# Holding back the first weight and input transfers on SyncE's queue, and moving the masks and sinks ahead, in an eight-core decoder trunk

## The chip, the cores and the metric

The kernel runs on one Trainium2 chip, the same program on each of its eight cores, with no transfer between cores. The metric is the device time of the slowest core in microseconds (us). Before the change it is 327.53 us, the median of three runs from 327.21 to 327.55 us.

## What is computed

Two layers of a decoder are run for a prompt of 1024 tokens (with 16 learned meta tokens ahead of it) and for eight samples of four tokens. Layer 0 mixes a short gated convolution and sliding-window attention; layer 1 mixes trailing averages; each layer ends in a squared-ReLU MLP. The beginning, around which the change lies, is a norm and one projection:

```
h = rmsnorm(x, norm_mix[0])
z = h @ w_in_even[0]                       # 1024 -> 2304 columns
xa, gc, gb, q, k, v = split(z)             # conv input, two gates, queries, keys, values
q, k = rmsnorm per head                    # 8 and 2 heads of 64
yb = attention(q, k, v, window 128, sinks) # scores + mask, softmax with a sink
x = x + concat(conv(xa, gc, gb), yb) @ w_out_even[0]
x = x + square(relu(rmsnorm(x) @ w_up[0])) @ w_down[0]
...                                        # layer 1, likewise
```

All of it is in 32-bit floats; the outputs are the new x of prompt and samples and the rolled caches and states.

## The kernel before, in words

Each core takes 128 prompt tokens with the 128 + 16 tokens ahead of them that the window and the pooling need, and one sample. Activations stand with channels on the 128 partitions: eight tiles of 128 channels by 276 tokens (`xT`, called residual in the profile; `acts` is x times the norm's gain).

All weights come as one stream of 128x128 tiles. Eight tiles are a block (512 KB), two blocks a chunk (1 MB). `w_raw` holds ten chunks. TensorE (`pe`) goes through the blocks in order and raises `block_done` at the last product of each (`product`, L405). Blocks 0 to 3 make k, v and two of the query tiles for all eight channel tiles (`first_products`): block b uses channel tiles 2b and 2b + 1, and its first half is all that k and v need, its second half goes to the queries. Blocks 4 and 5 make the other query tiles, 6 to 17 the convolution's columns; the products of norm, scores and softmax are put between blocks: the mean of squares of the norm after block 3 (L423), the scores after blocks 8 and 9, the transposes of the probabilities after blocks 12 and 13.

Before its first product TensorE does 33 products on a constant tile (L658). ScalarE scales the even channel tiles of x (L737), VectorE the odd ones (L1266), each pair as soon as it has landed.

The order of the loads is written out by hand on SyncE (`sp`). It asks for the first half of block 0 (`first_half(0)`, L335), the parameters (27 KB), the first pair of channel tiles of x (276 KB, L342), the second half of block 0, the second pair of x (L346), and so on up to half block 7, thirteen transfers, one behind the other with no wait between them. Each has a semaphore of its own: `half_in[0..7]` for the half blocks of 256 KB, `x_in[0..3]` for the pairs of x, `params_in`. Then blocks 4 and 5 go out, each when a further block is done (L331), the constants (L350), and the chunks from 3 on (L365), where chunk c waits for block c to have been done while the ten slots are first filled. Small loads stand between chunks: the old convolution state and the key and value caches ahead of chunk 5, the masks (266 KB) and the sinks (5 KB in rows of 40 bytes) ahead of chunk 6 (L353, L354), the pooling state ahead of chunk 7.

VectorE waits for the sinks and the masks in `softmax_max`, before it adds the mask to the first scores (L998, L1003). Nothing else reads them earlier. TensorE waits for each half block (`wait_raw`, `first_products`), for the scaled tiles of x, and for each chunk.

Of the kernel before, what the change touches and what calls it, by code (L numbers as in the profile page):

```python
# [91 lines left out]
G_ALL = 54  # L92
# [45 lines left out]
def trunk_program(nc, ins, outs):  # L138
    with ExitStack() as ctx:
        def sem(name):  # L140
            return ctx.enter_context(nc.semaphore(name))
# [3 lines left out]
        def place(name, shape, dtype=F32, at=None):  # L145
            size = 2 if dtype == BF16 else 4
            for s in shape[1:]:
                size *= s
            if at is None:
                at = where[0]  # L150
                where[0] = (at + size + 31) // 32 * 32
                assert where[0] <= nc.sbuf_usable_end, (name, where[0])
            return nc.alloc_sbuf_tensor_at(name, shape, dtype, offset=at)
# [3 lines left out]
        xT = place("residual", [P, KC, NX])  # L157
# [14 lines left out]
        prm = place("params", [P, G_ALL + 2])  # L172
# [64 lines left out]
        x_in = [sem(f"x_in{i}") for i in range(4)]  # L237
        half_in = [sem(f"half_in{i}") for i in range(2 * B_FIRST)]
        first_in = {b: sem(f"first_in{b}") for b in range(B_FIRST, CB * C_FIRST)}
        raw_in = [sem(f"raw_in{i}") for i in range(RAW_SLOTS)]  # L240
        const_in, masks_in, params_in, sinks_in = sem("const_in"), sem("masks_in"), sem("params_in"), sem("sinks_in")
# [42 lines left out]
        def raw_block(b):  # L284
            return w_raw[:, (b // CB) % RAW_SLOTS, (b % CB) * BW:(b % CB + 1) * BW]
# [39 lines left out]
        @block.sync  # L325
        def _(sp):

            stream = ins["stream"]

            def first_block(b):  # L330
                sp.dma_start(raw_block(b), stream[b // CB, :, b % CB * BW:(b % CB + 1) * BW]).then_inc(first_in[b], 16)  # L331

            def first_half(i):
                b, cols = i // 2, slice(BW // 2 * (i % 2), BW // 2 * (i % 2 + 1))
                sp.dma_start(raw_block(b)[:, cols], stream[b // CB, :, b % CB * BW:(b % CB + 1) * BW][:, cols])\  # L335
                    .then_inc(half_in[i], 16)

            for i in range(4):
                first_half(2 * i)
                if i == 0:  # L340
                    sp.dma_start(prm[:, 0:G_ALL], ins["params"]).then_inc(params_in, 16)
                    sp.dma_start(xT[:, 0:2, :], ins["x_cols"][:, 0:2, :]).then_inc(x_in[0], 16)  # L342
                first_half(2 * i + 1)
                if i < 3:
                    k = slice(2 * i + 2, 2 * i + 4)
                    sp.dma_start(xT[:, k, :], ins["x_cols"][:, k, :]).then_inc(x_in[i + 1], 16)  # L346
            for b in range(B_FIRST, CB * C_FIRST):
                sp.wait_ge(block_done, b - B_FIRST + 1)
                first_block(b)
            sp.dma_start(const[:, :], ins["const"]).then_inc(const_in, 16)  # L350
            for c in range(C_FIRST, CHUNKS):
                if c == 6:
                    sp.dma_start(masks[:, :], ins["masks"]).then_inc(masks_in, 16)  # L353
                    sp.dma_start(sinks[:, :], ins["sinks"]).then_inc(sinks_in, 16)  # L354
                if c == 5:
                    sp.dma_start(conv_old[:, :, :], ins["conv_state"]).then_inc(conv_state_in, 16)
                    sp.dma_start(k_cache[:, :], ins["k_cache"]).then_inc(caches_in, 16)
                    sp.dma_start(v_cache[:, :], ins["v_cache"]).then_inc(caches_in, 16)
                if c == 7:
                    sp.dma_start(pool_old[:, :, :], ins["pool_state"]).then_inc(pool_state_in, 16)  # L360
                if c < RAW_SLOTS:
                    sp.wait_ge(block_done, c)
                else:
                    sp.wait_ge(block_done, CB * (c - RAW_SLOTS + 1))
                sp.dma_start(w_raw[:, c % RAW_SLOTS, :], stream[c]).then_inc(raw_in[c % RAW_SLOTS], 16)  # L365


            for k, n in ((0, 2), (2, 2), (4, 2), (6, 1), (7, 1)):
                sp.wait_ge(y_ready, k + n)
                sp.dma_start(outs["y_cols"][:, k:k + n, :], xT[:, k:k + n, C_OWN:C_FAR]).then_inc(y_stored, 16)  # L370
            sp.wait_ge(y_stored, 80)
# [1082 lines left out]
```

## Time and profile before

| | us |
|---|---|
| median of three runs | 327.53 |
| the profiled execution | 327.6 |
| its span on the slowest core, first to last instruction | 325.8 |
| span of the fastest core | 323.9 |
| TensorE busy on the slowest core | 320.6 (98%) |
| loads and stores of one core | 84.87 MB, mean 261 GB/s |

The span is what the trace shows of a core; the rest of the profiled execution's time, 1.8 us, lies around it. Matmuls are pipelined, so the busy share of TensorE says only that it seldom waited. Times in the trace are counted from the core's first instruction. A SyncE row gives the time and length of an issue, not of the transfer; the time from the issue to the landing stands in the view of the DMA issues.

### The profile page before, as it was taken

To read this page: it belongs to the slowest core of one execution; us is meant where nothing else is said; L and a number is where in the kernel's file an instruction comes from. 1 tells how busy PE (TensorE), PEld (TensorE's weight loads), DVE (VectorE), ACT (ScalarE), POOL (GpSimd) and SP (SyncE) were. 2 spreads that over 40 slices of the span, in tenths; PEclk is the share of its full clock that TensorE was granted. 3 is DMA by queue.
4 is the path that set the end of the run, shared out by engine and by line. 5 is a ranking of instruction groups with operands and counts; after the bars stand their busy time and mean duration, and the time that the engine had idled before them with its cause. 6 is when DMAs were issued, how large, how long until landed. Compare 5 with 4: busy or idle time off the path is not lost.

```text
span 325.8 us, 5881 instructions; the slowest of 8 cores (323.9 to 325.8 us)
## 1 busy us (share of the span) xinstructions
PE 320.6 (98%) x2537; PEld 303.4 (93%) x2537; DVE 96.0 (29%) x244; ACT 78.7 (24%) x206; POOL 6.3 (2%) x19
## 2 busy tenths in 40 slices
PE   7999999999999999999999999999999999999997
PEld 5889897999999999975859999999999999999996
DVE  1322795311212222477733111773111110000000
ACT  2425262011212222466724111523111110000000
POOL 1000300100000000000000000000000000000000
PEclk9999999999999999999999999999999999999999
DMA  6999999997999999980698999997888889881000
GB/s 166 258 282 302 333 289 323 347 131 194 333 328 335 347 337 345 339 302 8 200 318 257 318 330 347 338 320 286 273 299 307 276 282 305 321 271 41 0 25 10
DMA packets 15370, 84.87 MB, mean 261 GB/s; under 512 B 2304, under 2 KB 3728, under 8 KB 5744
## 3 DMA queue, kind: packets, MB, share of 16 engines
q1 hardware_dynamic: 15072, 84.10, 80.9%
q0 software_dynamic: 272, 0.39, 0.4%
q8 instruction: 20, 0.33, 0.4%
q14 instruction: 6, 0.05, 0.1%
HBM read 83.72 MB, written 0.93 MB: 260 GB/s over the span
## 4 chain that ended last, share of the span: by engine, by line
PE 94%; DMA 3%; SPq 2%; issue 0%; DVE 0%
PE acc L405 81%; DMA w_raw<-in_stream 3%; PE acc L606 2%; PE acc L608 2%; PE acc L607 2%; PE acc L617 2%; SPq L335 1%; PE acc L486 1%; PE acc L526 1%; PE acc L512 1%; SPq L346 0%; PE acc L539 0%; PE acc L472 0%; PE acc L423 0%; PE acc L627 0%; PE acc L504 0%
## 5 line engine op out<-in xcount | busy, mean ns | idle before, releaser
L405 PE MATMUL acc<-acts,w_raw 128*128 128x147 f32 (+4 forms) x1312 | 164.7, 287 | 1.3 <-ACT acts L737 0.8
L405 PEld LDWEIGHTS acc<-acts,w_raw 128*128 128x128 f32 x1312 | 161.1, 190 | 5.1 <-issue 2.6
L405 PEld LDWEIGHTS acc<-hidden,w_raw 128*128 128x128 f32 x768 | 89.8, 191 | 0.8 <-issue 0.8
L405 PE MATMUL acc<-hidden,w_raw 128*128 128x132 f32 (+1 forms) x768 | 90.2, 281 | 0.0
L1143 DVE TENSOR_TENSOR w_lo<-w_raw,w_hi 128x512 fp32r<-128x512 f32 x32 | 21.3, 691 | 6.3 <-ACT w_hi L922 6.2
L912 ACT ACTIVATE hidden<-s_sb 128x294 f32<-128x294 f32 (+1 forms) x32 | 13.6, 427 | 36.7 <-DVE s_sb L1190 36.1
L922 ACT ACTIVATE w_hi<-w_raw 128x512 fp32r<-128x512 f32 x32 | 19.6, 629 | 5.1 <-PE acc L608 4.2
L1129 DVE TENSOR_SCALAR s_sb<-acc 128x294 f32<-128x294 f32 x16 | 7.4, 465 | 41.8 <-PE acc L405 41.8
L1349 DVE TENSOR_TENSOR residual<-residual,acc 128x132 f32<-128x132 f32 x8 | 2.3, 293 | 54.8 <-PE acc L405 54.8
L911 ACT ACTIVATE h_hi<-s_sb 128x256 fp32r<-128x256 f32 x16 | 6.7, 416 | 48.9 <-DVE s_sb L1129 48.9
L1190 DVE SCALAR_TENSOR_TENSOR s_sb<-acc,rs 128x264 f32<-128x264 f32 x14 | 6.1, 434 | 36.0 <-PE acc L405 35.9
L405 PE MATMUL acc<-mix,w_raw 128*128 128x147 f32 x128 | 16.2, 289 | 0.0
L405 PEld LDWEIGHTS acc<-mix,w_raw 128*128 128x128 f32 x128 | 16.1, 190 | 0.0
L737 ACT ACTIVATE acts<-residual,params 128x147 f32<-128x147 f32 (+2 forms) x20 | 7.8, 428 | 34.1 <-DVE residual L1102 18.2
L606 PE MATMUL acc<-w_hi,h_hi 128*128 128x512 f32 x32 | 12.9, 403 | 0.1
L608 PE MATMUL acc<-w_lo,h_hi 128*128 128x512 f32 x32 | 12.5, 391 | 0.0
L607 PE MATMUL acc<-w_hi,h_lo 128*128 128x512 f32 x32 | 12.5, 390 | 0.0
L606 PEld LDWEIGHTS acc<-w_hi,h_hi 128*128 128x128 f32 x32 | 6.0, 188 | 2.7 <-issue 1.6
L617 PE MATMUL acc<-w_raw,hidden 128*32 128x512 f32 x64 | 7.3, 595 | 0.0
L608 PEld LDWEIGHTS acc<-w_lo,h_hi 128*128 128x128 f32 x32 | 6.0, 188 | 1.3
L658 PE MATMUL acc<-busy 128*128 128x256 bf16 x33 | 5.7, 355 | 1.5 <-DVE busy L1243 1.5
L607 PEld LDWEIGHTS acc<-w_hi,h_lo 128*128 128x128 f32 x32 | 6.0, 188 | 1.1
(155 smaller groups left out, 150.0 us busy)
## 6 DMA issues: line engine op xcount, KB each, us to landing
w_raw<-in_stream SPq DMA_DIRECT2D x75, 1024.0 KB, 12.3
w_raw<-in_stream SPq DMA_DIRECT2D x8, 256.0 KB, 8.4
residual<-in_x_cols SPq DMA_DIRECT2D x4, 276.0 KB, 7.4
w_raw<-in_stream SPq DMA_DIRECT2D x2, 512.0 KB, 7.3
out_y_cols<-residual SPq DMA_DIRECT2D x3, 132.0 KB, 2.3
masks<-in_masks SPq DMA_DIRECT2D x1, 266.0 KB, 10.5
out_y_cols<-residual SPq DMA_DIRECT2D x2, 66.0 KB, 1.6
const<-in_const SPq DMA_DIRECT2D x1, 128.0 KB, 6.5
```

Of the source, the lines that this page charges most:

```text
L405: ins_ = nc.tensor.matmul(acc[:, bank, c0:c0 + n], w, x, start=first, stop=last)
L606: nc.tensor.matmul(own, h_hi[:, k, :], w_hi[:, k % SPLITS, :], start=k == 0, stop=False)
L607: nc.tensor.matmul(own, h_lo[:, k, :], w_hi[:, k % SPLITS, :], start=False, stop=False)
L608: nc.tensor.matmul(own, h_hi[:, k, :], w_lo[:, k % SPLITS, :], start=False, stop=k == NFF - 1)\
L617: ins_ = nc.tensor.matmul(acc[LAST * g:LAST * (g + 1), 6, :], hid[:, k, N_L0 - LAST:N_L0], raw, start=k0 == 0, stop=k0 == NFF - 4)
L737: return nc.scalar.activation(acts[:, k, c0:c0 + width], xT[:, k, c0:c0 + width], ACT.Copy, scale=gain(col + k))
L911: nc.scalar.activation(h_hi[:, 2 * p:2 * p + 2, :], s_sb[:, p % 2, :, 0:P], ACT.Square).then_inc(h_high, 1)
L912: nc.scalar.activation(hid[:, 2 * p:2 * p + 2, 0:n], s_sb[:, (h0 + p) % 2, :, 0:n], ACT.Square)\
L922: nc.scalar.activation(w_hi[:, k % SPLITS, :], raw_block(b)[:, 4 * P * (k % 2):4 * P * (k % 2 + 1)], ACT.Copy)\
L1129: nc.vector.tensor_scalar(s_sb[:, (h0 + p) % 2, :, 0:n], pair_out(PAIR_BANKS[pair0 + p], n), 0.0, None, ALU.max)\
L1143: nc.vector.tensor_tensor(w_lo[:, k % SPLITS, :], raw_block(b)[:, 4 * P * (k % 2):4 * P * (k % 2 + 1)], w_hi[:, k % SPLITS, :].bitcast(F32 ...
L1190: nc.vector.scalar_tensor_tensor(out=s, in0=out, scalar=0.0, in1=scale, op0=ALU.max, op1=ALU.mult)\
```

## The change

SyncE asks for the first five transfers at once (half block 0, parameters, x pair 0, half block 1, x pair 1). Each of the eight others is asked for only when a certain earlier one has landed, so that, parameters aside, four are under way. The order of the thirteen stays as it was. The loads of the masks and the sinks move from ahead of chunk 6 to ahead of chunk 4.

```diff
-            for i in range(4):
-                first_half(2 * i)
-                if i == 0:
-                    sp.dma_start(prm[:, 0:G_ALL], ins["params"]).then_inc(params_in, 16)
-                    sp.dma_start(xT[:, 0:2, :], ins["x_cols"][:, 0:2, :]).then_inc(x_in[0], 16)
-                first_half(2 * i + 1)
-                if i < 3:
-                    k = slice(2 * i + 2, 2 * i + 4)
-                    sp.dma_start(xT[:, k, :], ins["x_cols"][:, k, :]).then_inc(x_in[i + 1], 16)
+            def x_pair(i):
+                k = slice(2 * i, 2 * i + 2)
+                sp.dma_start(xT[:, k, :], ins["x_cols"][:, k, :]).then_inc(x_in[i], 16)
+
+            first_half(0)
+            sp.dma_start(prm[:, 0:G_ALL], ins["params"]).then_inc(params_in, 16)
+            x_pair(0)
+            first_half(1)
+            x_pair(1)
+            sp.wait_ge(half_in[0], 16)
+            first_half(2)
+            sp.wait_ge(x_in[0], 16)
+            first_half(3)
+            sp.wait_ge(half_in[1], 16)
+            x_pair(2)
+            sp.wait_ge(x_in[1], 16)
+            first_half(4)
+            sp.wait_ge(half_in[2], 16)
+            first_half(5)
+            sp.wait_ge(half_in[3], 16)
+            x_pair(3)
+            sp.wait_ge(x_in[2], 16)
+            first_half(6)
+            sp.wait_ge(half_in[4], 16)
+            first_half(7)
...
             for c in range(C_FIRST, CHUNKS):
-                if c == 6:
+                if c == 4:
                     sp.dma_start(masks[:, :], ins["masks"]).then_inc(masks_in, 16)
                     sp.dma_start(sinks[:, :], ins["sinks"]).then_inc(sinks_in, 16)
```

## Rows read from the trace of the kernel before

**Rows 1.** The cores: span and mean granted TensorE clock of each.
```profile
core 0: 325.8 us, clock 1.000
core 1: 324.9 us, clock 1.000
core 2: 325.8 us, clock 1.000
...
core 4: 323.9 us, clock 1.000
core 5: 325.7 us, clock 1.000
```

**Rows 2.** The chain of waits in order of time, core 0: start, length, what.
```profile
6.92 10.41 DMA w_raw<-in_stream
```

**Rows 3.** TensorE in order of time, core 0: start, length, group, idle before it.
```profile
7.96 8.97 PE L405 MATMUL acc<-acts,w_raw 128*128 128x276 f32 x48 [0.81 <-ACT acts L737]
17.38 3.13 PE L405 MATMUL acc<-acts,w_raw 128*128 128x276 f32 x16 [0.44 <-DMA w_raw<-in_stream]
20.35 0.63 PE L423 MATMUL acc<-sums,mean_w 128*128 128x276 f32 x2
```

**Rows 4.** TensorE in order of time on cores 1, 2 and 4 (the last two rows).
```profile
7.93 11.70 PE L405 MATMUL acc<-acts,w_raw 128*128 128x276 f32 x64
...
11.66 8.87 PE L405 MATMUL acc<-acts,w_raw 128*128 128x276 f32 x48 [0.76 <-DMA w_raw<-in_stream]
...
7.00 11.63 PE L405 MATMUL acc<-acts,w_raw 128*128 128x276 f32 x64
18.47 0.63 PE L423 MATMUL acc<-sums,mean_w 128*128 128x276 f32 x2
```

**Rows 5.** SyncE's issues in order of time: four rows of core 0, one of core 3.
```profile
0.74 0.37 SPq L335 DMA_DIRECT2D w_raw<-in_stream  x1
...
2.11 0.43 SPq L335 DMA_DIRECT2D w_raw<-in_stream  x1
...
4.50 1.60 SPq L335 DMA_DIRECT2D w_raw<-in_stream  x2
...
6.92 3.54 SPq L335 DMA_DIRECT2D w_raw<-in_stream  x2
...
6.50 1.19 SPq L335 DMA_DIRECT2D w_raw<-in_stream  x2
```

**Rows 6.** DMA issues, landing last: core 0 from 0.74, 2.11, 6.92; core 3 from 6.50.
```profile
w_raw<-in_stream SPq DMA_DIRECT2D x1, 256.0 KB, 3.5
...
w_raw<-in_stream SPq DMA_DIRECT2D x1, 256.0 KB, 5.8
...
w_raw<-in_stream SPq DMA_DIRECT2D x1, 256.0 KB, 10.4
...
w_raw<-in_stream SPq DMA_DIRECT2D x1, 256.0 KB, 7.5
```

**Rows 7.** Stretches, last columns clock, DMA share, GB/s: core 2, then core 3 twice.
```profile
7.50:9.50 2.00, 1.70 (x7) 1.44 (x8) 0.72 (x2) 1.76 (x4) 0.00 (x0) 1.00 0.99 119
...
7.50:9.50 2.00, 2.00 (x13) 1.71 (x11) 0.72 (x2) 1.23 (x3) 0.00 (x0) 1.00 1.01 353
...
15.00:16.50 1.50, 1.50 (x11) 1.37 (x11) 0.56 (x2) 0.00 (x0) 0.00 (x0) 1.00 0.88 150
```

**Rows 8.** Core 0: issue of masks, first mask addition; chunk 4's issue, landing, first reader.
```profile
23.45 0.88 SPq L353 DMA_DIRECT2D masks<-in_masks  x1
...
34.97 1.23 DVE L1003 TENSOR_TENSOR acc<-acc,masks 128x1024 f32<-128x1024 f32 x1 [0.66 <-PE acc L486]
...
20.54 0.33 SPq L365 DMA_DIRECT2D w_raw<-in_stream  x1
...
w_raw<-in_stream SPq DMA_DIRECT2D x1, 1024.0 KB, 8.9
...
30.79 2.16 PE L405 MATMUL acc<-acts,w_raw 128*128 128x147 f32 x16
```

## The prediction

> **What bounds the kernel now.** I read the cores first, then the chain of waits, then TensorE's order of time at the start of several cores, then SyncE's issues and their landings, and last the DMA rates by stretch. The clock is 1.000 on the cores, and three of them, 0, 2 and 5, span 325.7 to 325.8 us, core 1 324.9 and core 4 323.9 [rows 1]. On core 0 the chain runs through SyncE's issues of the front and one transfer, 10.41 us long from 6.92 [rows 2]; behind it stands TensorE's work, so the reader should look at what happens before the mean of the norm (L423). There core 0's TensorE starts its first products at 7.96, waits 0.81 us for the first scaled pair of x, waits 0.44 us at 17.38 for a half block, and begins the mean at 20.35 [rows 3]. From there to the end are 305.4 us (325.8 - 20.35). Core 4 does the same four blocks from 7.00 to 18.47 with no wait, 11.47 us, and has 305.4 us left (323.9 - 18.47) [rows 1, 4]. So every core is the same behind the mean, and **a core's span is the start of its first product, plus 11.5 us, plus its waits in the front, plus 305.4**. Core 2 waits 0.76 us at 11.66 for the half block that opens block 1; core 1 starts at 7.93, as late as core 0, and runs its 64 instructions without a wait [rows 4]. Only the waits of the late cores (0.9 us: 324.9 on core 1 against 325.8 on core 0 at the same start) and the start itself (7.0 to 8.0, set by the landing of the first x pair) can pay anything. Two tenths of a per cent, 0.65 us, is about what a measurement of this kernel can tell from no change.
>
> **The change part by part.**
>
> *Held back issues.* The order of the thirteen transfers stays; eight of them are asked for later. Nothing is removed from the data path. What could be gained is that the early transfers land sooner; what could be lost is that the queue runs dry between a landing and the next transfer's first bytes. Core 0 issues its first half block at 0.74 and it lands 3.5 us later with nothing ahead of it [rows 5, 6]; so one link of the new chain (landing, issue, landing) costs at most about 3.6 us when nothing is queued. The last critical transfer, half block 6, hangs on two links: half block 1, then x pair 2, then half block 6. On core 0 half block 1 now lands at 7.9 (2.11 + 5.8) and half block 6 at 17.3 (6.92 + 10.4) [rows 5, 6]. That is eight transfers in 9.4 us, 1.18 us each, or 4.7 us for four. At the rate the data moves now, a link therefore lasts 4.7 us; the 3.6 us of an empty queue hide under it, three transfers always lie ahead, and the wait costs 0. On core 3, whose data moves faster, four transfers of some 266 KB take 3.0 us at 353 GB/s [rows 7], so two links can cost up to 1.2 us; but half block 6 lands there at 14.0 (6.50 + 7.5) [rows 5, 6], and a core that starts at 7.93 wants it at 16.5 (three blocks of 2.87 us, a quarter of 11.47, later), so 2.5 us of margin cover it. Taken: 0. Bound above: one issue of 0.4 us [rows 5] that stands bare on core 0. Below: none by itself.
>
> *Do the held transfers make the early ones land sooner?* No row shows it, so both ends: nothing, or all waits gone (0.9 us). The row that is nearest: core 2 moves 119 GB/s from 7.5 to 9.5 us, when half block 2 should land, with its DMA engines busy 0.99 of the time; core 3 in the same stretch moves 353 at 1.01 [rows 7]. The engines of core 2 were not short of requests and not working on the wrong ones (landings follow the order of issue), they had slow packets. And core 3 falls to 150 GB/s from 15.0 to 16.5, at a share of 0.88 [rows 7], when half block 6 had landed at 14.0, half block 7 was next, and only blocks 4 and 5 and the constants stood behind it. A slow stretch thus comes with a short queue as with a long one, and I take 0 for this part. The Trainium skill (DMA: Bandwidth & Descriptors, rules for kernel authors) speaks against the edit: issue a DMA early and wait on its semaphore late. By that rule the held transfers could only be later; by the rows they are neither.
>
> *SyncE's own queue.* Behind the eight waits stand block 4, block 5, the constants and every chunk. Block 4 is now issued when block 0 is done (about 10.9, 7.96 + 2.9). With the waits it comes behind half block 7, which waits for half block 4: the fifth of the eight landings counted above, 7.9 + 5 x 1.18 = 13.8, plus an issue of 0.4, so 14.3. It is wanted at 20.8, right after the mean [rows 3], and its bytes stand behind the same bytes as before: half block 6 at 17.3, half block 7 at 18.5, and 512 KB at 353 GB/s [rows 7], 1.45 us, more: 20.0, an estimate. Taken: 0; above, 0.3 us. The constants behind it are first read after blocks 4 and 5. SyncE's issues of half blocks 4 and 5, and 6 and 7, took 0.8 us (1.60 for two) to 1.8 us (3.54 for two) [rows 5]; these long issues go, but nobody waits for them. Chunk 3 is issued after block 2 is done in both kernels. The waits read semaphores that no other engine resets, and POOL's queue is not passed by anything.
>
> *Masks and sinks.* Two DMAs move from ahead of chunk 6 to ahead of chunk 4, from 23.45 to about 17.3 (no wait stands before them). Before its first mask addition at 34.97 VectorE waits 0.66 us, and for the scores, not for masks or sinks [rows 8]. They are not the last to come, so landing sooner gains 0. The price: 266 KB in front of chunk 4 take 0.75 us at 353 GB/s [rows 7]; chunk 4 lands now at 29.4 (20.54 + 8.9) and is wanted at 30.79 [rows 8], so 0.6 us of margin stay: 0, above 0.5 us if a slow stretch falls there. The small state and cache loads are later by the same 0.75 us; the caches are read last, by the small scores behind block 9, on which no wait stands now.
>
> *Sum.* 0 + 0 + 0 + 0. Against the profiled execution (327.6 us, of which 325.8 are the span and 1.8 lie around it, 0.07 above the median of the runs) this gives **327.5 us**.
>
> **The rivals.**
>
> *The backlog causes the waits (faster).* For it: SyncE's issues of half blocks 6 and 7 took 3.54 us on core 0 [rows 5], and core 3, which does not wait, issued the same two in 1.19 us [rows 5]; eleven transfers asked for at once may themselves slow the packets. Against it: the two stretches of rows 7. If it holds, the waits of the late cores go, and cores 0 and 1, which start near 7.95, set the end: 324.9, 0.9 us less, 326.6 us. If the first pair of x lands sooner too, all cores start as core 4, near 7.0: 324.0, 325.8 us. The Trainium skill (DMA: Bandwidth & Descriptors, latency and other measured facts) says that HBM access takes longer at high load and that a lighter load shrinks a DMA's fixed cost, which would bring this about; that several transfers lie waiting in a queue need not be load, and no run shows it yet.
>
> *The queue runs dry (slower).* A link is longer than four transfers now take: a landing is told by the last of the engines, the others stand idle from their own last packet on, and slow stretches then hit a queue that holds less. Place: half block 6 on core 0. It decides from a link of 4.7 us, and each microsecond above comes twice: at 5.1 us half block 6 lands at 18.1, 0.8 us late, 328.3 us; at 5.5 us 1.6 us late, 329.1 us. For it: the 119 GB/s of core 2 [rows 7], at which four transfers take 8.9 us. Against it: the empty queue's 3.5 us [rows 6], and that such a stretch is paid already.
>
> **How the numbers follow.** No change, 0.43: the data path keeps its order and its slow stretches, and the slowest of eight cores is taken. The backlog rival, 0.37; it counts as faster only if every late core loses most of its wait, and a third of its chance has the earlier start with it. The dry queue, 0.20. Range: from 326.0 (between 325.8 and 326.6, so that about 0.1 is left out below) to 328.3 (half of the dry queue's cases, 0.1, lie above). The likeliest case's own range is 327.0 to 328.0: the largest single bound, 0.5 us, above, and half a wait gone below. So faster 0.37, within 0.2% 0.43, slower 0.20.
>
> **What would show it.** Right: cores start their products between 6.9 and 8.0 as now, the slowest cores still wait 0.6 to 0.9 us in the front, stretches of about 120 GB/s remain, the mean begins near 20.3 on the slowest core, and no new wait stands before chunk 4 or at the probabilities' transposes. The backlog rival is right if half block 2 lands before 10 us on all cores and the mean begins at 19.5 or sooner everywhere. The dry queue is right if stretches appear with a DMA share far under 0.9 between 5 and 15 us and half block 6 lands after 17.3. The prediction is wrong if the front's waits vanish, or if the span minus the start of the mean is no longer 305.4 us.

## The result, and the profile after

The changed kernel takes 332.72 us, the median of five runs (331.23 to 334.93), against 327.53 us: a ratio of 1.0153 with a 95% interval from 1.0128 to 1.0179. It is slower by 5.2 us, outside the range. In the first set of four kernels below (front_only, masks_only, hold6, hold_late) the granted clock fell later in the run, in the kernel before too, so of that set only the stretch up to the end of TensorE's block 17 is compared, where it was still 1.00 on all cores but six of hold6 and, behind a wait, one of front_only.

The profiled execution takes 331.95 us and its slowest core, core 4, spans 330.2, so the time around the span is 1.75 us, as before. The cores (span, mean granted clock):

```profile
core 0: 329.2 us, clock 1.000
core 1: 326.3 us, clock 1.000
...
core 4: 330.2 us, clock 0.995
...
core 6: 329.7 us, clock 0.995
core 7: 329.5 us, clock 1.000
```

Before, the eight lay within 2 us with none above 325.8 [rows 1]; now four stand at 329 to 330. Line numbers of the changed kernel are higher by 16 behind the front (L405 is L421, L423 is L439). The chain of waits of core 4 up to the mean of the norm, in order of time (start, length, what):

```profile
2.10 5.02 DMA w_raw<-in_stream
...
7.14 5.48 DMA residual<-in_x_cols
...
12.64 7.62 DMA w_raw<-in_stream
...
20.30 4.60 PE acc L421 x16
24.90 0.47 PE acc L439 x2
```

Where the chain of before had one transfer of 10.41 us that had been asked for at 6.92 [rows 2], this one has three behind each other, half block 1, x pair 2 and half block 6, the second and third asked for 0.02 us after the one before had landed. These are the two links on which the prediction hung half block 6, and here they last 5.48 and 7.62 us.

SyncE's issues on core 0 in order of time (start, length; L335 half blocks, L340 x pairs, L331 blocks 4 and 5; rows of two cover a pause between them), and the view of the DMA issues for the one that starts the first link there, x pair 2 at 7.56 (last number: us to landing):

```profile
4.13 2.79 SPq L335 DMA_DIRECT2D w_raw<-in_stream  x2
7.56 0.33 SPq L340 DMA_DIRECT2D residual<-in_x_cols  x1
7.93 0.91 SPq L335 DMA_DIRECT2D w_raw<-in_stream  x2
10.35 0.33 SPq L340 DMA_DIRECT2D residual<-in_x_cols  x1
11.37 2.72 SPq L335 DMA_DIRECT2D w_raw<-in_stream  x2
14.13 0.91 SPq L331 DMA_DIRECT2D w_raw<-in_stream  x2
```

```profile
residual<-in_x_cols SPq DMA_DIRECT2D x1, 276.0 KB, 3.8
```

A single issue is now 0.33 to 0.43 us long; the long ones of [rows 5] are gone, and nobody gained by it. Block 4 is asked for at 14.13 on core 0. TensorE in order of time on cores 0, 4, 6 and 7 (in brackets the idle time before the row and what ended it):

```profile
13.79 5.00 PE L421 MATMUL acc<-acts,w_raw 128*128 128x276 f32 x24 [0.48 <-DMA w_raw<-in_stream]
20.46 1.27 PE L421 MATMUL acc<-acts,w_raw 128*128 128x148 f32 x8 [1.67 <-DMA w_raw<-in_stream]
21.57 0.63 PE L439 MATMUL acc<-sums,mean_w 128*128 128x276 f32 x2
24.18 4.29 PE L421 MATMUL acc<-acts,w_raw 128*128 128x148 f32 x32 [1.98 <-DMA w_raw<-in_stream]
...
7.40 9.03 PE L421 MATMUL acc<-acts,w_raw 128*128 128x276 f32 x48
20.30 4.60 PE L421 MATMUL acc<-acts,w_raw 128*128 128x276 f32 x16 [3.87 <-DMA w_raw<-in_stream]
24.74 0.63 PE L439 MATMUL acc<-sums,mean_w 128*128 128x276 f32 x2
...
27.79 3.48 PE L421 MATMUL acc<-acts,w_raw 128*128 128x149 f32 x16 [2.48 <-DMA w_raw<-in_stream]
...
8.82 12.54 PE L421 MATMUL acc<-acts,w_raw 128*128 128x276 f32 x64 [1.48 <-ACT acts L753]
21.20 0.63 PE L439 MATMUL acc<-sums,mean_w 128*128 128x276 f32 x2
24.21 4.29 PE L421 MATMUL acc<-acts,w_raw 128*128 128x148 f32 x32 [2.39 <-DMA w_raw<-in_stream]
```

The reader sees three places that run dry, a different one for each core: a half block of block 3 (core 4, 3.87 us; core 0, 1.67), block 4 (1.98 and 2.39), chunk 3 (core 6, 2.48). Before there were waits of 0.44 to 0.81 us [rows 3, 4] and none at block 4. On core 4 block 3 then takes 4.60 us instead of the 3.13 of [rows 3]: the engine has just stood still, and the windows show the granted clock below 1.00. Core 4, busy time of each engine by stretch (the last three columns are granted clock, DMA share, GB/s):

```profile
7.50:9.50 2.00, 2.00 (x11) 1.66 (x10) 0.72 (x2) 1.13 (x3) 0.00 (x0) 1.00 0.76 143
...
14.50:17.00 2.50, 1.93 (x12) 1.54 (x11) 2.06 (x5) 1.08 (x2) 0.00 (x0) 1.00 0.80 168
17.00:19.00 2.00, 0.00 (x0) 0.00 (x0) 0.00 (x0) 0.00 (x0) 0.00 (x0) 1.00 0.97 169
19.00:21.00 2.00, 0.70 (x2) 0.57 (x3) 0.00 (x0) 0.00 (x0) 0.00 (x0) 0.72 0.93 285
```

The same core had 1.01 and 354 GB/s from 7.5 to 9.5 before. In this stretch the DMA share was 1.0 in the mean over the cores before, on those with fast packets and on those with slow ones ([rows 7] show one of each); now it is 0.50 to 0.76 on cores 0, 4, 6 and 7.

The sum for core 4: from the start of its first product (7.40) to the mean (24.74) are 17.34 us instead of 11.47 [rows 4], so 5.87 more: 3.87 of wait, 1.47 of the slower block (4.60 - 3.13), and 0.5 in shorter gaps. From the mean to the end are 305.5 us (330.2 - 24.74), the 305.4 of before. On cores 6 and 7 the waits lie behind the mean, but nothing is lost or won behind block 17: its last product starts at 63.86 on core 4, at 62.94 on core 0 and before at 59.49 on core 2, each time 266.3 us ahead of the core's end. So **the end of block 17, taken here and below as the start of its last product, measures the whole effect**, and the experiments are compared there.

### The profile page after: what moved, and what is told of

It reads as the page before. It is cut to its first block, busy times and chain, and to the rows that moved or that the text cites. A ratio compares the mean times of both kernels' runs of the same rounds, so it can differ in the third digit from the quotient of the medians.

```text
span 330.2 us, 5881 instructions; the slowest of 8 cores (326.3 to 330.2 us)
## 1 busy us (share of the span) xinstructions
PE 322.3 (98%) x2537; PEld 304.5 (92%) x2537; DVE 95.8 (29%) x244; ACT 78.7 (24%) x206; POOL 6.1 (2%) x19
## 4 chain that ended last, share of the span: by engine, by line
PE 93%; DMA 5%; SPq 0%; issue 0%; DVE 0%
PE acc L421 80%; DMA w_raw<-in_stream 4%; PE acc L622 2%; PE acc L623 2%; PE acc L624 2%; PE acc L633 2%; DMA residual<-in_x_cols 2%; PE acc L502 1%; PE acc L542 1%; PE acc L528 1%; PE acc L555 0%; PE acc L488 0%; PE acc L439 0%; PE acc L643 0%; PE acc L520 0%; PE acc L471 0%
## 5 line engine op out<-in xcount | busy, mean ns | idle before, releaser
L421 PE MATMUL acc<-acts,w_raw 128*128 128x147 f32 (+4 forms) x1312 | 166.3, 288 | 3.9 <-DMA w_raw<-in_stream 3.9
L421 PEld LDWEIGHTS acc<-acts,w_raw 128*128 128x128 f32 x1312 | 162.1, 191 | 8.1 <-DMA w_raw<-in_stream 4.1
L421 PEld LDWEIGHTS acc<-hidden,w_raw 128*128 128x128 f32 x768 | 89.8, 190 | 0.8 <-issue 0.8
L421 PE MATMUL acc<-hidden,w_raw 128*128 128x132 f32 (+1 forms) x768 | 90.2, 280 | 0.0
L421 PE MATMUL acc<-mix,w_raw 128*128 128x147 f32 x128 | 16.2, 288 | 0.0
L421 PEld LDWEIGHTS acc<-mix,w_raw 128*128 128x128 f32 x128 | 16.1, 190 | 0.0
## 6 DMA issues: line engine op xcount, KB each, us to landing
masks<-in_masks SPq DMA_DIRECT2D x1, 266.0 KB, 11.1
```

Source lines behind the costliest of these rows:

```text
L421: ins_ = nc.tensor.matmul(acc[:, bank, c0:c0 + n], w, x, start=first, stop=last)
```

## The experiments

The table holds the kernels with whole times, in order of what they hold back. Ratio and interval are against the kernel before on the same chip. The other columns are worked out from the traces as means over the eight cores: busy share of the DMA engines in two stretches, what a core moved from 7.5 to 19 us, the same divided by the share, and the end of block 17 (mean; the slowest core).

```
                 under way       ratio                   share     share      GB/s     GB/s      block 17 ends, us
                                                         7.5-9.5   12-14.5    7.5-19   while busy  mean   slowest
before           all asked for   1                       1.00      1.01       284      300       58.74  59.49
changed kernel   4               1.0153 [1.0128,1.0179]  0.74      0.88       210      244       61.86  63.86
front_again      4               1.0127 [1.0081,1.0173]  0.79      0.86       193      222       62.90  65.53
hold_early       4, first five   1.0106 [1.0081,1.0130]  0.78      0.88       241      258       60.13  62.38
hold_late_again  4, last three   1.0060 [1.0038,1.0081]  0.97      0.76       237      259       60.40  62.28
hold5            5               1.0021 [0.9992,1.0051]  0.96      0.99       265      270       58.40  59.43
hold6_again      6               0.9988 [0.9965,1.0010]  0.97      0.96       270      275       58.71  59.37
hold8            8               1.0008 [0.9986,1.0029]  1.01      1.03       283      287       59.32  60.51
masks_again      all asked for   0.9997 [0.9982,1.0012]  1.02      1.05       287      303       58.98  59.38 (cores 0, 1, 4 to 7)
```

**Which part of the change.** *front_only* and, again on another chip, *front_again* have the eight waits alone; the other edit is taken back:

```diff
-                if c == 4:
+                if c == 6:
                     sp.dma_start(masks[:, :], ins["masks"]).then_inc(masks_in, 16)
```

> The eight waits of the changed kernel, with masks and sinks left ahead of chunk 6. If the waits carry the loss: 331 to 333 us, as the changed kernel, with DMA shares near 0.75 between 7.5 and 9.5 us. If the masks in front of chunk 4 carry a part: nearer to 327.5 by that part, 329 to 330 us.

> The eight waits of the change alone, masks and sinks where they were. Theory (the waits carry the whole loss): ratio 1.011 to 1.018, as the changed kernel's 1.015; block 17 ends on the slowest core 3.5 to 5.5 us later than in the kernel before. Rival (half of the loss is the masks' and sinks'): ratio below 1.009.

*masks_only* and *masks_again* are the kernel before with that edit alone:

```diff
-                if c == 6:
+                if c == 4:
                     sp.dma_start(masks[:, :], ins["masks"]).then_inc(masks_in, 16)
```

> The kernel before, with masks and sinks moved ahead of chunk 4 and no new wait. If the waits carry the loss: 327.5 us, within 0.5. If the masks do: 329 us or more, with TensorE waiting for chunk 3 or 4.

> Masks and sinks alone ahead of chunk 4, no waits in the front. The prediction's value: 0, its bound 0.5 us, as chunk 4 lands nearer to its use. Expected: ratio 0.999 to 1.0015; chunk 4 lands about 1 to 2 us later, with waits for it before block 8 of 0 to 0.7 us on some cores. Rival (the move carries a part of the loss): ratio 1.003 or more.

Measured: front_only ends block 17 at 61.98 in the mean and 64.80 on the slowest core, front_again at 62.90 and 65.53 (6.0 us later than before, half a us beyond what was expected), with a ratio of 1.0127. masks_only ends it at 58.78 and 59.44, as the kernel before, and masks_again has 0.9997 [0.9982, 1.0012]. Chunk 4 lands later with the masks ahead of it (masks_only 26.8 to 30.6 us, before 25.8 to 29.5), and no row of TensorE shows a wait for it. **The eight waits carry the loss; the move of masks and sinks costs nothing that can be measured.** front_again's TensorE on core 1, in order of time, shows waits one after the other:

```profile
13.61 1.27 PE L421 MATMUL acc<-acts,w_raw 128*128 128x148 f32 x8 [0.93 <-DMA w_raw<-in_stream]
16.35 3.13 PE L421 MATMUL acc<-acts,w_raw 128*128 128x276 f32 x16 [1.47 <-DMA w_raw<-in_stream]
21.90 4.68 PE L421 MATMUL acc<-acts,w_raw 128*128 128x276 f32 x16 [2.41 <-DMA w_raw<-in_stream]
```

**How much must be under way.** In *hold6* and *hold6_again* six transfers are under way, with six waits (not eight, as the second expectation says; the diff is against the changed kernel):

```diff
             x_pair(1)
+            first_half(2)
+            first_half(3)
             sp.wait_ge(half_in[0], 16)
-            first_half(2)
+            x_pair(2)
             sp.wait_ge(x_in[0], 16)
-            first_half(3)
+            first_half(4)
...
```

> The changed kernel with six transfers of the front under way in place of four, each asked for when the one six places ahead has landed. If four are too few to cover a link (queue runs dry): the shares of the DMA engines between 7.5 and 9.5 us come back to 0.9 or more and the time falls to 327 to 329 us. If any hold costs, because all cores then move in step or block 4 is asked for behind the front: 330 us or more.

> As the changed kernel, but six transfers are under way instead of four (half block 2 asked for at once, each later transfer one landing pair sooner); masks and sinks as in the changed kernel. Theory (the queue runs dry because four transfers are used up before a landing has led to the next bytes): the mean DMA share from 7.5 to 9.5 us is 0.95 or more instead of 0.74, TensorE's block 17 ends on the slowest core within 0.4 us of the kernel before (59.5 us) instead of 63.9, ratio to the kernel before 0.998 to 1.003. Rival (each wait costs its issue or its semaphore, however much lies in the queue; all eight waits remain): block 17 ends at 61.5 us or later, ratio 1.008 or more.

*hold5* is the step between (half block 2 at once, seven waits), *hold8* the step beyond (half blocks 2, 3, 4 and x pair 2 at once, four waits):

```diff
             x_pair(1)
+            first_half(2)
             sp.wait_ge(half_in[0], 16)
-            first_half(2)
-            sp.wait_ge(x_in[0], 16)
             first_half(3)
...
```

> As the changed kernel, but five transfers are under way instead of four; all eight... seven waits of it remain (half block 2 is asked for at once), masks and sinks as in the changed kernel. Theory (what is under way must cover a landing, an issue and a landing): with 3.5 to 3.8 us for an unqueued link, five transfers of some 262 KB cover 345 to 375 GB/s, about what a core draws in its good stretches, so only a small part of the loss stays: mean end of TensorE's block 17 over the cores 0.3 to 1.3 us later than in the kernel before (the change: 3.1), DMA share from 7.5 to 9.5 us 0.85 to 0.95, ratio 1.000 to 1.006. Rival (the loss goes with the number of waits): mean end 2.5 us or more later, ratio 1.009 or more.

> Eight transfers under way, four waits left (before half block 5, x pair 3, half blocks 6 and 7), masks and sinks as in the changed kernel. Theory (depth alone): no difference from the kernel before, ratio 0.998 to 1.002, block 17 ends at 59.5 us +- 0.3. Rival (the masks and sinks two chunks sooner carry a part of the loss): ratio 1.004 or more, with a new wait before chunk 4 or at the chunks behind it. Rival (a shorter queue still pays if it never runs dry): 0.997 or less.

Measured: with six under way the loss is gone, 0.9988 [0.9965, 1.0010], the share from 7.5 to 9.5 us is 0.97, and block 17 ends at 59.37 on the slowest core. (Cores 0 and 1 of hold6 ended it at 59.17 and 58.23.) With five it is 1.0021 [0.9992, 1.0051], block 17 0.3 us sooner in the mean than before: less loss than was expected. Six and seven of the eight waits stand here; if each cost its share of the change's 1.5%, the ratios would be 1.011 and 1.013, both outside the intervals. So it is not the wait as such, nor its issue, that costs. **Between four and five transfers of some 260 KB lies the point from which the queue stays filled.** Five is near that edge: of the nine runs on which hold5's ratio rests, eight took 327.41 to 328.50 us, but one took 331.75, with a core at 330.0 us and a granted clock of 0.995, as in the changed kernel. The slowest core of hold6_again, core 2, goes through blocks 0 to 3 without a wait after its start, and the slowest of hold5, core 5, has one like that of before [rows 3]:

```profile
8.71 11.71 PE L419 MATMUL acc<-acts,w_raw 128*128 128x276 f32 x64 [1.55 <-ACT acts L751]
20.25 0.63 PE L437 MATMUL acc<-sums,mean_w 128*128 128x276 f32 x2
```

```profile
7.93 8.84 PE L420 MATMUL acc<-acts,w_raw 128*128 128x276 f32 x48 [1.35 <-ACT acts L752]
17.34 3.13 PE L420 MATMUL acc<-acts,w_raw 128*128 128x276 f32 x16 [0.57 <-DMA w_raw<-in_stream]
```

hold8's slowest cores lose about 1 us elsewhere: the front is as before, but core 6 waits for chunk 4, before which the masks now go, and core 1 0.58 us for chunk 3. TensorE of core 6 in order of time:

```profile
31.66 2.27 PE L417 MATMUL acc<-acts,w_raw 128*128 128x147 f32 x16 [0.73 <-DMA w_raw<-in_stream]
```

The ratio over eight runs, 1.0008, does not tell this from no change, and hold6_again, with the masks in the same place, has no such wait on any core. The move thus has thin cover rather than a price.

**Which waits.** *hold_early* has the first five waits only; its diff against the changed kernel is below. *hold_late* and *hold_late_again* have the other three only (the five before them taken away in the same manner):

```diff
...
-            sp.wait_ge(half_in[3], 16)
             x_pair(3)
-            sp.wait_ge(x_in[2], 16)
             first_half(6)
-            sp.wait_ge(half_in[4], 16)
             first_half(7)
```

> The changed kernel with only the last three waits (before x pair 3, half blocks 6 and 7); the first five held transfers are asked for at once, as before. Block 4 and all behind it are still asked for late. If the late asking of block 4 and what follows carries the loss: 330 us or more, with TensorE waiting for block 4 or chunk 3. If the dry stretch after the first landings carries it: 327.5 to 329 us, half block 6 landing by 17.5 us.

> Only the last three waits of the change (before x pair 3, half blocks 6 and 7); masks and sinks as in the changed kernel. Theory (block 4 is asked for behind them, too late to keep the engines busy): share from 7.5 to 9.5 us as before, 0.7 to 0.85 from 12 to 14.5 us, mean end of block 17 1.0 to 1.8 us later than before, ratio 1.003 to 1.007. Rival (all of the loss comes from the early waits): within 0.4 us, ratio below 1.002.

> Four under way, but only the first five waits of the change (before half blocks 2, 3, x pair 2, half blocks 4 and 5); x pair 3 and half blocks 6 and 7 are asked for right behind them. Masks and sinks as in the changed kernel. Theory (the DMA engines' idle time early in the front is never made up): DMA share from 7.5 to 9.5 us about 0.74 as in the change, full again from 12 us, mean end of block 17 1.2 to 2.2 us later than before, ratio 1.003 to 1.008. Rival (only the late asking for block 4 counts; an early gap is made up, since three transfers more then stand in the queue): mean end within 0.5 us of before, ratio below 1.002.

Measured: hold_late ends block 17 at 60.13 in the mean, hold_late_again at 60.40, 1.4 to 1.7 us later than before, and its ratio is 1.0060; hold_early at 60.13, 1.4 us later, with 1.0106, above the 1.003 to 1.008 expected. **Both halves cost, and their parts (1.1 and 0.6%) add up to about the whole.** hold_late_again's core 0 shows how the second half works: SyncE asks for block 4 behind half block 7 at 13.95, the share from 12 to 14.5 us is 0.64, and TensorE then waits for half block 6 and for block 4. First SyncE's issues, then windows, then TensorE:

```profile
12.92 0.98 SPq L335 DMA_DIRECT2D w_raw<-in_stream  x2
13.95 1.11 SPq L331 DMA_DIRECT2D w_raw<-in_stream  x2
```

```profile
12.00:14.50 2.50, 2.50 (x16) 2.20 (x15) 1.16 (x3) 1.08 (x2) 0.00 (x0) 1.00 0.64 161
```

```profile
19.43 3.13 PE L416 MATMUL acc<-acts,w_raw 128*128 128x276 f32 x16 [1.86 <-DMA w_raw<-in_stream]
22.40 0.63 PE L434 MATMUL acc<-sums,mean_w 128*128 128x276 f32 x2
23.52 4.29 PE L416 MATMUL acc<-acts,w_raw 128*128 128x148 f32 x32 [0.49 <-DMA w_raw<-in_stream]
```

hold_early's ratio is larger than its mean delay, since the slowest core counts (62.38 against 59.49) and the clock adds to it. Its core 2, TensorE in order of time, then windows:

```profile
18.61 4.81 PE L418 MATMUL acc<-acts,w_raw 128*128 128x276 f32 x16 [2.35 <-DMA w_raw<-in_stream]
23.26 0.63 PE L436 MATMUL acc<-sums,mean_w 128*128 128x276 f32 x2
```

```profile
17.00:19.00 2.00, 0.39 (x1) 0.39 (x2) 0.97 (x3) 0.00 (x0) 0.00 (x0) 0.91 0.97 235
19.00:21.00 2.00, 2.00 (x5) 1.46 (x5) 0.00 (x0) 0.00 (x0) 0.00 (x0) 0.50 1.03 387
```

After the wait of 2.35 us the block runs with a granted clock of 0.50 (1.2 instead of 2.4 GHz) and takes 4.81 instead of 3.13 us, though the data come at 387 GB/s by then. Its shares were full again only from 14.5 us (1.03), not from 12 (0.88 from 12 to 14.5).

**Could the start come sooner?** *x_first* is the kernel before with the parameters and the first pair of x ahead of half block 0:

```diff
             for i in range(4):
-                first_half(2 * i)
                 if i == 0:
                     sp.dma_start(prm[:, 0:G_ALL], ins["params"]).then_inc(params_in, 16)
                     sp.dma_start(xT[:, 0:2, :], ins["x_cols"][:, 0:2, :]).then_inc(x_in[0], 16)
+                first_half(2 * i)
                 first_half(2 * i + 1)
```

> The kernel before with one edit: the parameters and the first pair of x are asked for ahead of half block 0, no waits, masks and sinks where they were. Theory (the start of the first product is set by the landing of the first pair of x, and the rest follows from it): the first pair lands about 0.5 us sooner on every core, the first products start 0.3 to 0.6 us sooner, half block 0 lands before them; ratio 0.9985 to 0.9995 as the later waits on slow stretches stay. Rival (the rate of the data sets the end of the front, not the start): same, 0.9995 to 1.0015, with longer waits in blocks 0 and 1. Rival (half block 0 becomes the last to land): start as late as now or later.

Measured: 1.0021 [0.9994, 1.0048]. The pair lands at 4.2 to 6.3 us (before 6.1 to 7.2), but half block 0 at 6.2 to 8.9 (before 4.2 to 5.5). On core 3, issued at 1.64, it takes 7.2 us against 3.5 on core 0 before [rows 6], and the first product waits for it:

```profile
8.89 11.73 PE L405 MATMUL acc<-acts,w_raw 128*128 128x276 f32 x64 [1.16 <-DMA w_raw<-in_stream]
```

The theory falls: half block 0 now lands last on every core, after 8.5 us on four of the eight, where TensorE waits 0.62 to 1.82 us for it, and the products start at 8.1 us in the mean instead of 7.6. Nor was the pair of x all that set the start before: TensorE waited for it on cores 0, 2 and 5 alone (0.53 to 0.81 us); on the others its 33 products on the constant tile lasted until then. No version beat the kernel before beyond its measurement.

## Why the prediction was wrong, point by point

*What bounds the kernel* held in part. A core's time is still its start, its products and its waits, but the waits no longer all lie in the front: behind the mean 305.5 us remain on core 4, and 307.6, 309.9 and 308.3 on cores 0, 6 and 7, where waits stand behind it. The prediction itself named that as a sign of being wrong. The landing of the first pair of x set the start on three cores only. On core 4 the slower block and the gaps, 2.0 us, stood in no term.

*Held back issues* is the step that failed. It named the right chain and took it to cost 0, because a link's 3.6 us would hide under the 4.7 us (four times 1.18) that the data under way would last; it cost the whole 5.2 us. Three things were wrong with that. The 4.7 was the mean pace of core 0 up to half block 6, slow stretches included, and was then used as the time that four transfers need on every core; in a good stretch they need 3.0 us at 353 GB/s [rows 7], as the same paragraph said of core 3, and then the engines stand idle, 0.74 busy instead of 1.00. It took the empty queue's 3.6 us for the longest a link can last; of these two links the shortest on any core was about that (3.8 us for x pair 2 on core 0), and core 4 had 5.48 and 7.62. And the lost time was counted once, against the margin of half block 6, while most of it is not made up: the mean core had moved 4.52 MB by 19 us before and 3.67 after, and 0.85 MB at the 284 GB/s of before is 3.0 us, close to the 3.1 us by which block 17 ends later. A small shortfall is made up: with five and six under way the mean core had moved 4.36 and 4.28 MB, and block 17 ended no later. On core 0 the two links (3.8 and 4.5 us) were shorter than forecast and half block 6 landed at 15.9, ahead of the 17.3 of before; the core lost 3.5 us all the same, at half block 7 and block 4.

*SyncE's own queue* failed in its second half. Block 4 was forecast to be asked for at 14.3 on core 0 and was, at 14.13. It was to land at 20.0 and landed 10.0 us after its issue, at 24.1, since half block 7 had itself come 2.4 us later than before (20.4 for 18.0) and the engines had been idle in between (0.71 busy from 12 to 14.5 us). "Its bytes stand behind the same bytes as before" left out that it used to be asked for at 11.1, while bytes were still moving. The bound of 0.3 us stands against waits of 1.98 and 2.39 us.

*Do the held transfers make the early ones land sooner?* Forecast 0. For the first pair of x so it was: it lands at 6.0 to 8.1 us (before 6.1 to 7.2), with slow stretches still there (100 GB/s on core 7 from 9.5 to 12 us). Half block 2 did come sooner, at 9.1 us in the mean of the cores instead of 9.9 (with five under way also 9.1), but half block 3 was already later, 10.9 instead of 10.7. The backlog rival had that much to it, but its signs did not come: half block 2 lands after 10 us on cores 4 and 7, and the mean of the norm begins at 19.2 to 24.7 us, not at 19.5 or sooner everywhere. The Trainium skill (DMA: Bandwidth & Descriptors, rules for kernel authors), which the prediction quoted against the edit, was the better guide: ask early, wait late. The runs agree at four under way, with 1.0153; at six, with 0.9988 [0.9965, 1.0010], asking later cost nothing.

*The queue runs dry*, priced at 328.3 to 329.1 us and given 0.20, is what happened; its signs came: a share of 0.74 in the mean from 7.5 to 9.5 us, and half block 6 after 17.3 on cores 1, 3, 4 and 7. On core 4 its own formula works: links of 5.48 and 7.62 us are 0.8 and 2.9 us over 4.7, together 3.7, and the wait was 3.87. That it comes so close is partly luck: half block 1 landed 0.8 us before the 7.9 it starts from, and core 4 wanted half block 6 at 16.43, 0.9 us before its 17.3. What was missing is a link above 5.5 us, the second path through block 4 and chunk 3, and the slower clock behind a long wait (1.5 us on core 4), which stood in no term. The queue does not empty at once: from 7.5 to 9.5 us no core has a moment without a packet under way, but fewer than twelve run at the same time for 0.45 of this stretch in the mean (before 0.00, with six under way 0.03), which fits engines that idle while others still work. The Trainium skill (DMA: Bandwidth & Descriptors, why a DMA increments its semaphore by 16 and not by 1) says that the engines of one transfer finish independently and only all sixteen mean that the data are there. The trace agrees that they finish apart: in the changed kernel the first and the last of them are 1.3 to 3.2 us apart for half block 0, and 5.4 us for half block 6 on core 4.

*Masks and sinks*: forecast 0, bound 0.5; measured 0.9997 [0.9982, 1.0012].

Left open: of the fall from 284 to 210 GB/s between 7.5 and 19 us, the share explains 0.95 to 0.86, about a third; the rest is that the engines move less while busy, 300 to 244 GB/s. That this goes with the number of transfers under way is shown by the table, with one profiled execution of each kernel; why is not. Nor is it known what part of a long link the last engine's lateness has; a wait for fewer than all sixteen was not tried.

## What to carry to other kernels

Before holding transfers back, compare the bytes that stay under way with the rate of a good stretch times the time from issue to landing on an empty queue, not with mean paces. Here that is 353 GB/s [rows 7] times 3.6 us, an estimate of 1.27 MB: some 1.05 MB cost 1.5%, 1.3 MB and more nothing that could be measured. That the edge lies there is shown for this kernel alone. A landing that asks for the next transfer makes a chain, and what it lets the engines idle can be lost for all that comes behind on the same queue, so follow the queue to its first late consumer, not only to the transfer that was critical before. Then look at TensorE's clock behind the new wait.

## What the runs showed of the hardware

- The fewer transfers were asked for, the less the DMA engines moved while they were busy: 300 GB/s a core with all asked for, 287 with eight, 275 with six, 270 with five, 244 and 222 with four (7.5 to 19 us, mean of eight cores, one profiled execution each).
- TensorE ran at 1.2 GHz for a while after some of the longer waits: 16 products took 4.60 us (3.87 us of wait before), 4.68 (2.41) and 4.81 (2.35) instead of 3.13, and 32 products on core 5 of front_again 7.69 (1.96) instead of the 5.90 of the 32 before them. It did not after the 2.39 us of core 7 of the changed kernel, where 32 products took 4.29 us (4.19 without a wait before them).
- In x_first, half block 0, asked for 0.9 us later and behind 303 KB, landed 1.9 to 4.5 us later, core by core.
